# Hybrid encoder layer on eight cores: rotation angles in one broadcast product, only the rims of the convolution input cleared, first-stage loads reordered, transposed x read back from tile 20

## The edit

The 32 products of the eight frequencies with one column of positions become one tensor_tensor with broadcast operands. The four copies into the table `cs` move behind the moves of the first two transposed tiles, and only two tiles of x, instead of four, are cast and transposed ahead of the first projection; `x_ahead` gives which tiles follow when. Of `uTb` only the 16 columns at either end are cleared, in two instructions. On GpSimd the load of the convolution columns comes behind the first masks, and the load of `winf` behind the 62 diagonal matrices `dg`. SyncE waits for the sixth piece of `win0` before it loads tiles 2 to 7 of x. The first four reads of `xs` are issued at tile 20 of the front, after a wait for the first store of transposed tiles, instead of at its end after a wait for all of them.

```diff
@@ -395,7 +395,7 @@
         d_st0 = sem("d_st0")
         d_hg, d_hu, d_e2, d_e3, d_e4, d_e5, d_e6 = [sem("d_" + n) for n in ("hg", "hu", "e2", "e3", "e4", "e5", "e6")]
 
-        N_POOLC = 13
+        N_POOLC = 14
 
 
         on_pool = [s["kind"] == 16 and s["rp"] % 4 != 3 for s in steps]
@@ -504,6 +504,10 @@
                                 in_=qk[T % 2][:, c * 128:(c + 1) * 128], identity=ident[:])
             i.then_inc(a_qktr, 1)
 
+        def x_ahead(T):
+
+            return {0: [2], 1: [3], 2: [4], 3: [5, 6], 4: [7, 8]}.get(T, [T + 4] if T + 4 < 32 else [])
+
         def pe_front(e):
             def xtr(T):
                 e.wait_ge(a_cast, T + 1)
@@ -515,13 +519,13 @@
                 i.then_inc(a_xtr, 1)
 
             e.wait_ge(c_pool, 2)
-            for T in range(4):
+            for T in range(2):
                 xtr(T)
             for T in range(32):
                 pe_qk(e, T)
                 pe_vv(e, T)
-                if T + 4 < 32:
-                    xtr(T + 4)
+                for t in x_ahead(T):
+                    xtr(t)
                 if T:
                     pe_tt(e, T - 1)
                 if T % 4 == 3:
@@ -738,12 +742,10 @@
             cast(1)
             e.wait_ge(c_rope, ROPE_TO_SIN)
             e.activation(out=sn[:], in_=th[:], func=AF.Sin).then_inc(c_sin, 1)
-            cast(2)
-            cast(3)
             e.wait_ge(l_pp, 16)
             for T in range(32):
-                if T + 4 < 32:
-                    cast(T + 4)
+                for t in x_ahead(T):
+                    cast(t)
                 act_qk(e, T)
                 if T % 4 == 3:
                     for cc in range(2):
@@ -881,9 +883,9 @@
                 step(e.memset(invf[:, i:i + 1], INVF[i]))
             n = 9
             e.wait_ge(c_rope, n)
-            for t in range(NT):
-                step(e.tensor_scalar_mul(out=th[:, 0, t, :], in0=invf[:], scalar1=pos_f[:, t:t + 1]))
-            n += NT
+            step(e.tensor_tensor(out=th[:, 0], in0=AP(invf, 0, [[8, 128], [0, NT], [1, 8]]), in1=AP(pos_f, 0, [[NT, 128], [1, NT], [0, 8]]),
+                                 op=ALU.mult))
+            n += 1
             e.wait_ge(c_rope, n)
             step(e.tensor_scalar_add(out=th[:, 1], in0=th[:, 0], scalar1=PI / 2))
             e.wait_ge(c_rope, n + 1)
@@ -906,14 +908,16 @@
             step(e.scalar_tensor_tensor(out=th[:], in0=kf[:], scalar=2 * PI, in1=th[:], op0=ALU.mult, op1=ALU.add))
             e.wait_ge(c_rope, n + 10)
             step(e.tensor_scalar(out=th[:], in0=th[:], scalar1=PI, scalar2=-PI, op0=ALU.min, op1=ALU.max))
+
+        ROPE_TO_SIN = 9 + 1 + 11
+
+        def dve_rope_table(e):
             e.wait_ge(c_sin, 1)
-            step(e.tensor_copy(out=cs[:, :, 0:8], in_=sn[:, 1]))
-            step(e.tensor_copy(out=cs[:, :, 8:16], in_=sn[:, 1]))
-            step(e.tensor_scalar_mul(out=cs[:, :, 16:24], in0=sn[:, 0], scalar1=-1.0))
-            step(e.tensor_copy(out=cs[:, :, 24:32], in_=sn[:, 0]))
+            e.tensor_copy(out=cs[:, :, 0:8], in_=sn[:, 1]).then_inc(c_rope, 1)
+            e.tensor_copy(out=cs[:, :, 8:16], in_=sn[:, 1]).then_inc(c_rope, 1)
+            e.tensor_scalar_mul(out=cs[:, :, 16:24], in0=sn[:, 0], scalar1=-1.0).then_inc(c_rope, 1)
+            e.tensor_copy(out=cs[:, :, 24:32], in_=sn[:, 0]).then_inc(c_rope, 1)
             e.wait_ge(c_rope, ROPE_TO_SIN + 4)
-
-        ROPE_TO_SIN = 9 + NT + 11
 
         def dve_rot(e, T):
             tt, o = T % 32, turn_bank[("QK", T)] * 512
@@ -958,16 +962,17 @@
                     e.wait_ge(l_xst[g % 2], 16 * (g // 2))
                 e.tensor_copy(out=xT[g % 2][:, T % 4].rearrange("p c t -> p (c t)"), in_=bank16(3 + T % 2, 1024)).then_inc(a_xev, 1)
 
+            for T in range(2):
+                xev(T)
+            dve_rope_table(e)
             e.wait_ge(l_pp, 16)
-            for T in range(4):
-                xev(T)
             for T in range(32):
                 dve_rot(e, T)
                 if T == 0:
                     e.wait_ge(c_pool, N_POOLC)
                 dve_vv(e, T)
-                if T + 4 < 32:
-                    xev(T + 4)
+                for t in x_ahead(T):
+                    xev(t)
                 if T:
                     dve_tt(e, T - 1)
                 if T % 4 == 3:
@@ -1107,26 +1112,27 @@
             load_win(e, win0, 0, l_win)
             for t in vt:
                 e.memset(t[:], 1.0).then_inc(c_pool, 1)
-            for dc in range(8):
-                e.dma_start(out=win0[:, dc, 768:1280], in_=win_d.ap()[dc * 128:(dc + 1) * 128, 2304:2816]).then_inc(l_winc[dc], 16)
-            e.memset(uTb[:], 0.0).then_inc(c_pool, 1)
+            e.memset(uTb[:, :, 0:16], 0.0).then_inc(c_pool, 1)
+            e.memset(uTb[:, :, S + 16:S + 32], 0.0).then_inc(c_pool, 1)
             e.memset(onesf[:], 1.0 / 256.0).then_inc(c_pool, 1)
             e.memset(epsT[:], EPS).then_inc(c_pool, 1)
             e.memset(oneT[:], 1.0).then_inc(c_pool, 1)
             e.memset(mbase[:], 1.0).then_inc(c_pool, 1)
-            e.wait_ge(c_pool, 11)
+            e.wait_ge(c_pool, 12)
             e.affine_select(out=mbase[:], in_=mbase[:], compare_op=ALU.is_ge, fill=0.0, base=0, pattern=[[1, 256]],
                             channel_multiplier=-1).then_inc(c_pool, 1)
-            e.wait_ge(c_pool, 12)
+            e.wait_ge(c_pool, 13)
             e.affine_select(out=mbase[:], in_=mbase[:], compare_op=ALU.is_ge, fill=0.0, base=128, pattern=[[-1, 256]],
                             channel_multiplier=1).then_inc(c_pool, 1)
-            e.wait_ge(c_pool, 13)
+            e.wait_ge(c_pool, 14)
 
             col = 0
             for (j0, n) in ((192, 64), (64, 192), (0, 256), (0, 256), (0, 192), (0, 64)):
                 e.tensor_copy(out=m1[:, col:col + n].rearrange("p (r m) -> p r m", r=16),
                               in_=AP(mbase, j0, [[256, 128], [1, 16], [16, n // 16]])).then_inc(c_mask, 1)
                 col += n
+            for dc in range(8):
+                e.dma_start(out=win0[:, dc, 768:1280], in_=win_d.ap()[dc * 128:(dc + 1) * 128, 2304:2816]).then_inc(l_winc[dc], 16)
             for (c0, j0, n) in ((0, 192, 64), (64, 64, 128), (192, 0, 64)):
                 for r in range(4):
                     e.tensor_copy(out=m4[:, 256 * r + c0: 256 * r + c0 + n].rearrange("p (r m) -> p r m", r=4),
@@ -1134,11 +1140,11 @@
             for r in range(2):
                 e.tensor_copy(out=m16[:, 384 * r: 384 * r + 192], in_=mbase[:, 64:256]).then_inc(c_mask, 1)
                 e.tensor_copy(out=m16[:, 384 * r + 192: 384 * r + 384], in_=mbase[:, 0:192]).then_inc(c_mask, 1)
-            load_win(e, winf, 1, l_wf)
             e.wait_ge(l_pp, 16)
             for cc in range(2):
                 for j in range(31):
                     e.tensor_scalar_mul(out=dg[:, cc, j, :], in0=ident[:], scalar1=pp[:, cc * 31 + j: cc * 31 + j + 1]).then_inc(c_dg, 1)
+            load_win(e, winf, 1, l_wf)
 
         def pool_fused(e):
             todo = [(c, half) for c in range(NFC) for half in range(2)]
@@ -1227,9 +1233,13 @@
             load_x(1)
             e.dma_start(out=pos_i[:], in_=pos_d.ap()).then_inc(l_pos, 16)
             e.dma_start(out=pp[:], in_=pp_d.ap()).then_inc(l_pp, 16)
+            e.wait_ge(l_win[5], 16)
             for T in range(2, 8):
                 load_x(T)
             for T in range(32):
+                if T == 20:
+                    for t in range(32, 36):
+                        load_xs(e, t)
                 if T + 8 < 32:
                     load_x(T + 8)
                 if T % 4 == 3:
@@ -1241,13 +1251,10 @@
                 if T % 4 == 0 and T:
                     store_qk(e, T // 4 - 1)
             store_qk(e, 7)
-            for T in range(32, 36):
-                load_xs(e, T)
 
         def load_xs(e, T):
             if T == 32:
-                for s_ in l_xst:
-                    e.wait_ge(s_, 16 * 4)
+                e.wait_ge(l_xst[0], 16)
             if T >= 36:
                 e.wait_ge(a_pj, 2 * (T - 4) + 2)
             e.dma_start(out=xs[T % 4][:].rearrange("p c t -> p (c t)"), in_=xTd.ap()[T % 32]).then_inc(l_xs[T % 4], 16)
```

## What the kernel has to compute

```python
proj = x @ w_in                                   # 1024 -> 3*768 + 2*256
q, k, v, c_val, c_gate = split(proj)
q = apply_partial_rope(heads(q), positions)       # first 16 of 64 dims of each head
k = apply_partial_rope(heads(k), positions)
# ang = positions * inv_freq (8 of them); cos(ang), sin(ang)
for window, dilation in ((128, 1), (512, 4), (2048, 16)):
    o, lse = dilated_band_attention(q, k, v, dilation, window // (2 * dilation))
attn = softmax over the three lse, weighted sum of the three o
u = (c_val + b0) * sigmoid(c_gate + b1)
u = silu(layer_norm(depthwise_conv(u, width 31)))  # zero padding of 15 at both ends
m = concat(attn, u) @ w_out
x = layer_norm(alpha * x + m)
f = (silu(depthwise_conv(gate, width 3)) * up) @ w_ffn_out   # gate, up = x @ w_ffn_in
x = layer_norm(alpha * x + f)
```

## The kernel as it stood

| what | value |
|---|---|
| profiled execution, span of its slowest core | 2191.17 us, 2189.6 us |
| spans of the eight cores | 2162.9 to 2189.6 us |
| granted TensorE clock, mean of each core | 0.957 to 0.963 |
| TensorE busy in the span | 1918.4 us (88%) |
| chain that ended last: TensorE, VectorE, issue, ScalarE, DMA | 66%, 11%, 8%, 6%, 4% |
| TensorE busy from 0 to 40 us | 5.82 us |
| TensorE busy from 60 to 216 us | 142.10 of 156.00 us |
| TensorE busy from 216 to 225 us | 2.19 of 9.00 us |
| DMA engines' mean busy share, 0 to 40, 40 to 60, 60 to 216 us | 1.02, 1.04, 0.56 |

### Profiler output for the unedited kernel

How to read it: one execution, slowest core, us unless ns; L and a number is a source line. 1 busy time by engine, 2 the same in 40 slices (tenths; PEclk the granted TensorE clock), 3 DMA queues, 4 the chain that set the end, 5 groups by cost and what they waited for, 6 DMA issues and landing times.

```text
span 2189.6 us, 43748 instructions; the slowest of 8 cores (2162.9 to 2189.6 us)
## 1 busy us (share of the span) xinstructions
PE 1918.4 (88%) x15296; PEld 1148.3 (52%) x15296; DVE 1166.0 (53%) x2024; ACT 868.4 (40%) x1245; POOL 482.8 (22%) x768
## 2 busy tenths in 40 slices
PE   3998699688989999884489999999999999999996
PEld 2554366356654545453155555555555555555562
DVE  6443256265564655553356464664646646465552
ACT  2332156355556677674133132331323323233230
POOL 9300232521224242132310201102011020110202
PEclk9999899799999999977799999999999999999998
DMA  9663868765683625253944453544635446353441
GB/s 192 188 184 105 213 139 193 131 161 135 120 166 62 134 59 117 66 75 84 218 137 167 131 190 112 180 159 133 193 117 178 152 137 197 117 176 120 145 145 58
DMA packets 242886, 311.24 MB, mean 142 GB/s; under 512 B 141040, under 2 KB 178032, under 8 KB 241776
## 3 DMA queue, kind: packets, MB, share of 16 engines
q1 hardware_dynamic: 172624, 249.70, 39.0%
q0 software_dynamic: 70048, 58.73, 14.1%
HBM read 261.19 MB, written 83.89 MB: 158 GB/s over the span
## 4 chain that ended last, share of the span: by engine, by line
PE 66%; DVE 11%; issue 8%; ACT 6%; DMA 4%; SPq 2%; POOL 1%; DVEq 0%; ACTq 0%; POOLq 0%
PE ps L719 14%; PE ps L702 10%; PE ps L708 10%; PE ps L488 8%; PE ps L580 5%; PE ps L680 5%; PE ps L637 4%; PE ps L495 2%; DVE d_tt L1079 2%; PE ps L620 2%; DMA d_mx<-mixTd 2%; DVE d_aT L1038 2%; DVE d_y L1060 2%; PE ps L604 1%; ACT c_pt L782 1%
## 5 line engine op out<-in xcount | busy, mean ns | idle before, releaser
L708 PE MATMUL ps<-d_x1T,d_wb 128*128 128x512 bf16 x1408 | 336.0, 380 | 28.4 <-DVE d_aT L1038 28.4
L702 PE MATMUL ps<-d_x1T,d_wb 128*128 128x258 bf16 x2816 | 346.3, 274 | 1.3 <-POOL d_x1T L1210 1.3
L860 ACT ACTIVATE d_tt<-ps,s_pp 128x512 f32<-128x512 f32 x176 | 136.8, 777 | 500.1 <-PE ps L702 500.1
L702 PEld LDWEIGHTS ps<-d_x1T,d_wb 128*128 128x128 bf16 x2816 | 275.3, 98 | 73.3 <-issue 1.5
L719 PE MATMUL ps<-d_wfo_b,d_aT 128*128 128x512 bf16 x1408 | 305.2, 379 | 0.0
L1079 DVE SCALAR_TENSOR_TENSOR d_tt<-ps,s_pp,d_tt 128x512 f32<-128x512 f32 x176 | 132.0, 750 | 193.2 <-ACT d_tt L860 193.2
L719 PEld LDWEIGHTS ps<-d_wfo_b,d_aT 128*128 128x128 bf16 x1408 | 137.7, 98 | 166.2
L708 PEld LDWEIGHTS ps<-d_x1T,d_wb 128*128 128x128 bf16 x1408 | 131.1, 97 | 173.1 <-issue 36.4
L989 DVE TENSOR_TENSOR c_pt<-c_pt,s_m 128x1024 bf16<-128x1024 bf16 (+1 forms) x192 | 140.3, 732 | 139.2 <-ACT c_pt L782 137.9
L580 PE MATMUL ps<-c_qt,c_kt 64*128 64x64 bf16 (+3 forms) x1992 | 172.7, 228 | 21.5 <-ACT c_pt L782 16.8
L782 ACT ACTIVATE c_pt<-ps 128x1024 bf16<-128x1024 f32 (+1 forms) x192 | 184.3, 989 | 12.7 <-PE ps L580 11.1
(11 more groups left out here) (128 smaller groups left out, 2565.7 us busy)
## 6 DMA issues: line engine op xcount, KB each, us to landing
d_wb<-wfis SPq DMA_DIRECT2D x176, 512.0 KB, 4.1
a_xf<-x SPq DMA_DIRECT2D x32, 512.0 KB, 5.8
p_xs<-xTd SPq DMA_DIRECT2D x64, 256.0 KB, 4.5
d_xr<-x SPq DMA_DIRECT2D x32, 512.0 KB, 7.4
x1d<-d_y POOLq DMA_DIRECT2D x32, 512.0 KB, 5.8
d_x1r<-x1d SPq DMA_DIRECT2D x32, 512.0 KB, 4.4
out<-d_y POOLq DMA_DIRECT2D x32, 512.0 KB, 4.1
wfis<-w_fi POOLq DMA_DIRECT2D x44, 256.0 KB, 8.6
```

Source lines behind the costliest of these rows:

```text
L702: i = e.matmul(bank(2 * (n % 2) + half, 258), lhsT=w[:, dc, 0:128], rhs=x1Ts[:, dc, half * 256: half * 256 + 258], start=(dc == 0), stop=( ...
L708: i = e.matmul(bank(4 + n % 2), lhsT=w[:, dc, 128:256], rhs=x1Ts[:, dc, 1:513], start=(dc == 0), stop=(dc == 7))
L860: e.activation(out=tt_[n % 3][:], in_=AP(ps, (n % 2) * 1024 + 1, [[4096, 128], [512, 2], [1, 256]]), func=AF.Identity, scale=pp[:, 72 + c ...
```

## On the chip

New time over old: 0.9946, so faster.

The changed kernel takes 2176.41 us at the median of 15 runs, against 2187.86 us for the kernel before in the same rounds. The ratio is 0.9946, with a 95% interval of 0.9933 to 0.9960: about 0.5% faster, some 12 us, in the forecast direction and of about 0.6 of the forecast size. The medians include executions in which the cores of one die or of both ran at a lower clock; the ratios and their intervals leave those out, so the kernels are judged by ratios. 0.1% of this time is 2.2 us.

A forecast was written before the change was run, and what follows sets the result against it. The prediction took TensorE to bound the kernel, with gains where it stands still: 12 us at the head plus 8 us at the handover, 20 us of 2191, giving 2171 us, range 2148 to 2195.

The forecast's parts named there:

- The 32 products: Head, VectorE's table: 32 small products take 14.97 us, one product about 0.5, so the angles end some 14.5 us earlier.
- Clearing the rims: Head, GpSimd: clearing only the rims was claimed to lie off the path, with no gain counted.
- The weights were said to be last: Head: last of eight weight pieces lands near 26 us or a little sooner; first projection at 24 us, 14 us earlier.
- Two microseconds were taken off for late tiles: Front: tiles 2 and 3 of x arrive late, so 2 us come off the 14 us gained at the first projection.
- the prediction counted 12: Front: gain of 12 us from the earlier first projection, carried through because TensorE paces the front.
- The handover: Front to fused stage: reads issued at tile 20 remove the 6.81 us wait and most of the slow start, 8 us.
- The later stages: Stages after the handover: claimed only to shift, with no gain or loss of their own.
- the 20 of the sum: Whole kernel: 12 us from the head plus 8 us from the handover, 20 us of 2191, about 0.9%.
- The strongest rival: Held-back tiles of x starve the front; longer lowered TensorE clock in later stages costs some 20 us: about 2205 us.

## Afterwards

### Why the prediction was right in direction and too high in size

The main cause of the 0.5% is that attention starts 15.4 us earlier, by the means of the eight cores of one execution each: 8.6 us are won by the end of the front, and 6.8 us at the handover to the fused stage, where TensorE no longer waits for the read-back of transposed tiles. With the read-back moved alone in the old kernel attention started 7.6 us earlier, and the time was 0.9978 (0.9955 to 1.0001) of that before; averaged over the eight cores, the executions that this ratio counts took 2169.7 us against 2175.8.

In the front, three things share the 17.8 us by which the first projection starts earlier. One product instead of 32, alone in the old kernel, moved it from 36.9 to 30.4 us. The changed kernel with the whole convolution input cleared, which has that product and the new order of tiles, table copies and loads, had it at 25.9. Clearing only the rims brought it to 19.1. Holding tiles 2 to 7 of x back until six pieces of weights have landed does not move this start, but without it TensorE waited within the first projection: the front ended 5.1 us later, and the time was 0.9991 (0.9973 to 1.0009) of that before, against 0.9946 (0.9933 to 0.9960).

**The 32 products were said to cost 14.97 us, and one product to save 14.5.** This is the step that failed. Some 8.9 us of the 14.97 were a standstill: eight products in flight, the longest of 9751 ns where the median product took 285 ns, all ended near 21.6 us, soon after GpSimd's clear of 128x8256 elements (14.00 to 21.06 us). With the one product alone in the old kernel the stall moved to a later instruction of the table (a cast or a comparison of 512 elements, 8.4 to 9.5 us), the first projection came 6.5 us earlier rather than 14.5, and the time stayed at 0.9998 (0.9982 to 1.0015). With the rims alone cleared, the 32 old products took 7.24 us on one core and one product 0.42; at the end of the front that is worth 1.9 us, and in the time nothing that can be measured: 0.9928 (0.9902 to 0.9953) with the 32 products put back, from three executions.

**Clearing the rims was said to lie off the path.** Wrong. With the whole buffer cleared again in the changed kernel, one instruction of the table took 7.92 us, the first projection came at 25.9 us instead of 19.1 (means of the cores), the front ended 3.0 us later, and the ratio went from 0.9946 to 0.9967 (0.9953 to 0.9981). The Trainium skill, "SBUF — State Buffer", section "Who interferes with whom", says that VectorE's copies, casts and tensor_scalar can enter modes that take the port pair shared with GpSimd, where the later comer is blocked entirely, while an instruction with two SBUF inputs contends with GpSimd's reads but not with its mere writes. The traces agree: the rows that stood still are TENSOR_SCALAR and CAST, and the TENSOR_TENSOR product beside another clear took 0.42 us. In the old kernel the products that stood still started 1.3 to 2.2 us before the row of the clear does; spans on GpSimd are rough, and why is left open.

**The weights were said to be last, with the first projection at 24 us.** Not so in the changed kernel. Held-back tiles of x let a piece of weights land in 11.0 us instead of 17.5, and the first projection came at 19.1 us, as soon as VectorE had a tile ready, with no wait for a piece on any core. Without the hold a piece took 16.5 us; the first projection started at 19.4 but then waited 4.5 to 7.3 us in all for pieces on each core.

**Two microseconds were taken off for late tiles.** Too little. Of 17.8 us won at the first projection, 8.6 are left at the end of the front, where the prediction counted 12. By the means of the cores, 4.6 go between the first projection and the first convolution product (15.5 us before, 20.1 after), where tile 2 of x arrives late: on one core its load was issued at 17.47 us and took 7.61, and TensorE stood 3.30 us.

Another 4.6 go from there to the end of the front (163.4 us before, 168.0 after). VectorE must wait there for a late store of transposed tiles before it can use their buffer again, 2.3 to 7.9 us on the eight cores of the changed kernel; on one core the chain that ended last shows two stores of 9.00 and 15.86 us. Behind the standstills TensorE also runs at its lower clock. On that core it stood 3.81 us, and the next projection took 3.24 us instead of 1.89, at a granted clock of 0.5 (1.2 of 2.4 GHz) from 59.5 to 62.9 us. Before, the clock stayed at its upper level from some 40 us to the end of the front on all eight cores; after, it fell within this stretch on seven, and on the eighth the stretch took 164.0 us, against 166.0 to 169.5 on the others. The kernels divide by the order of tiles: in all five profiled kernels with the new order the stretch took 166.7 to 170.8 us, and in all three with the old order, where VectorE waited 1.2 us at most, 163.3 to 163.4. I suspected the late load of the second weights of colliding with that store; putting it early again made the front end 2.7 us later still (ratio 0.9970), so it is better late. Which part of the new order makes the store late was not tried, nor were the later convolution weights by themselves.

**The handover was said to give 8 us.** Right in kind and nearly in size: from the end of the front to the start of attention 38.6 us became 31.8. The first projection of the fused stage waits 1.06 us instead of 6.81 and runs at full pace.

**The later stages were said only to shift.** Not quite. Attention started 15.4 us earlier, against the 20 of the sum, and the time shows 12 us. From the start of attention to that of the MLP stage, where the code is the same, the eight profiled kernels (before, changed, six variants) took 771.2 to 787.2 us (777.8 before, 781.7 after). That goes with TensorE's granted clock, which moves between 1.2 and 2.4 GHz: over this stage its mean was 0.930 in the shortest and 0.918 in the longest, 0.924 before and 0.921 after, and over the 64 cores of these executions length and clock have a correlation of -0.84 (-1 would be a straight falling line). These are single executions, so a difference of 4 us in that stage is no sure loss of the change. But two variants fall short in their times too: the product alone started attention 4.1 us earlier and took 0.9998 of the time, the changed kernel without the hold 9.8 us earlier and 0.9991. What lowers the clock there is open.

The strongest rival, held-back tiles that starve the front while a lowered clock in the later stages costs 20 us more, was in part true: the tiles do arrive late, but holding them back wins more than it loses, and the stage of attention grew by 4 us, not 20.

### What to carry to other kernels

A merged row of many small instructions is to be opened before it is priced: here the longest of 32 was thirty times the median, most of the row was a wait on a neighbour and not work, and the neighbour was to be changed as well. When the first microseconds have full DMA engines, order the loads by first need; an early start is worth only what the next loads and the next stores can follow, and a standstill behind it is paid twice where the clock falls in it (3.81 us of idle time, then a projection of 3.24 us instead of 1.89).

### What the runs showed of the hardware that was not expected

Beside a clear on GpSimd of 128x8256 bf16 elements (7.0 us) eight VectorE products of 8 elements a partition, in flight together, last 8.9 to 9.75 us each, and one instruction of 256 elements lasts 7.92 us where it took 0.29 us in another run, without any semaphore between them; the profile books this as busy time of VectorE. A piece of weights of 192 KB takes 11.0, 16.5 or 17.5 us to land, depending on whether tiles of x load beside it (held back, not held back, and in the kernel before). In the front of the old kernel TensorE's granted clock stays at 1.0 from some 40 us on, on all eight cores, with 142.10 us busy on the slowest core in the 156.00 from 60 to 216 us; in the changed kernel, with 3.81 us of idle time on one core, it falls to 0.5 for 3.4 us there, and for 3.4 to 6.8 us on six other cores.
